# Decoder block in split single precision: x loaded later, late condition tiles sooner, another order at the layer seams

**Profiler page.** One profiled execution on the slowest core, in us unless ns is written; L12 is line 12 of the kernel. 1 busy time (PEld: TensorE's weight loads), 2 busy tenths in 40 slices (PEclk: granted clock), 3 DMA queues, 4 the chain that ended last, 5 costly groups with the idle time before them and its releaser, 6 DMA issues.

```text
span 1887.7 us, 21307 instructions
## 1 busy us (share of the span) xinstructions
PE 1860.7 (99%) x8392; PEld 1539.4 (82%) x8392; DVE 1304.8 (69%) x1355; ACT 859.3 (46%) x979; POOL 0.2 (0%) x4
## 2 busy tenths in 40 slices
PE   6999999999999999999999999999999999999998
PEld 5888888888888888888887888888888888888886
DVE  7998888888887887776655676666655554444464
ACT  6555543333444444645543446444443334444443
POOL 0000000000000000000000000000000000000000
PEclk9999999999999999999999999999999999999999
DMA  9998889998898897685454566777765665556563
GB/s 383 415 415 331 331 337 373 371 357 347 333 349 340 341 350 280 262 319 210 141 183 145 201 239 216 260 280 278 257 210 193 195 190 191 189 190 212 189 194 139
DMA packets 117890, 506.61 MB, mean 268 GB/s; under 512 B 13728, under 2 KB 13984, under 8 KB 98464
## 3 DMA queue, kind: packets, MB, share of 16 engines
q1 hardware_dynamic: 117792, 505.27, 73.4%
HBM read 503.10 MB, written 2.12 MB: 268 GB/s over the span
## 4 chain that ended last, share of the span: by engine, by line
PE 97%; DVE 1%; DMA 1%; ACT 1%; SPq 0%; issue 0%; DVEq 0%; ACTq 0%
PE banks L1117 31%; PE banks L1119 31%; PE banks L1118 31%; PE banks L1150 1%; DMA ada_early<-w_ada_tiles 1%; PE banks L1171 0%; PE banks L1184 0%; PE banks L1224 0%; ACT scratch L750 0%; DVE w_lo L861 0%; PE banks L1195 0%; PE banks L1212 0%; PE banks L1203 0%; DVE scratch L873 0%; ACT scratch L703 0%
## 5 line engine op out<-in xcount | busy, mean ns | idle before, releaser
L861 DVE TENSOR_TENSOR w_lo<-w_raw,w_hi 128x1024 fp32r<-128x1024 f32 x652 | 794.4, 1223 | 490.3 <-ACT w_hi L652 489.5
L652 ACT CAST w_hi<-w_raw 128x1024 fp32r<-128x1024 f32 x652 | 684.9, 1052 | 965.5 <-PE banks L1119 913.0
L1117 PE MATMUL banks<-w_hi,x_split 128*128 128x512 f32 x1776 | 700.1, 394 | 3.2 <-DVE x_split L980 2.5
L1119 PE MATMUL banks<-w_hi,x_split 128*128 128x512 f32 x1776 | 692.8, 390 | 0.0
L1118 PE MATMUL banks<-w_lo,x_split 128*128 128x512 f32 x1776 | 691.9, 390 | 0.0
L1117 PEld LDWEIGHTS banks<-w_hi,x_split 128*128 128x128 f32 x1776 | 333.8, 188 | 72.8 <-issue 3.8
L1119 PEld LDWEIGHTS banks<-w_hi,x_split 128*128 128x128 f32 x1776 | 333.7, 188 | 70.5
L1118 PEld LDWEIGHTS banks<-w_lo,x_split 128*128 128x128 f32 x1776 | 334.0, 188 | 67.3
L1117 PE MATMUL banks<-w_hi,hidden 128*128 128x512 f32 x704 | 274.3, 390 | 0.0
L1119 PE MATMUL banks<-w_hi,hidden 128*128 128x512 f32 x704 | 273.9, 389 | 0.0
L1118 PE MATMUL banks<-w_lo,hidden 128*128 128x512 f32 x704 | 273.9, 389 | 0.0
(11 more groups left out here) (132 smaller groups left out, 631.0 us busy)
## 6 DMA issues: line engine op xcount, KB each, us to landing
w_raw<-w_chunks SPq DMA_DIRECT2D x656, 512.0 KB, 4.2
ada_raw<-w_ada_tiles SPq DMA_DIRECT2D x102, 1024.0 KB, 6.1
ada_early<-w_ada_tiles SPq DMA_DIRECT2D x32, 1024.0 KB, 9.2
ada_raw_low<-w_ada_tiles SPq DMA_DIRECT2D x10, 1024.0 KB, 6.4
gate_row<-gate_rows SPq DMA_DIRECT2D x3, 1024.0 KB, 5.5
residual<-x_t SPq DMA_DIRECT2D x2, 1024.0 KB, 8.0
out_t<-residual SPq DMA_DIRECT2D x4, 512.0 KB, 3.1
table<-tables SPq DMA_DIRECT2D x1, 1664.0 KB, 9.4
```

Source lines behind the costliest of these rows:

```text
L652: nc.scalar.copy(w_parts(c)[0], raw[:, c % RING, :]).then_inc(hi_ready, 1)
L861: nc.vector.tensor_tensor(lo, raw[:, c % RING, :], hi.bitcast(F32), ALU.subtract).then_inc(lo_ready, 1)
L1117: nc.tensor.matmul(o, x_hi, hi, start=(first and k == k0), stop=False, skip_group_check=True)
L1119: ins = nc.tensor.matmul(o, x_lo, hi, start=False, stop=(last and k == k0 + KC - 1), skip_group_check=True)
```

**Timings so far.**

| what | value |
|---|---|
| time, median of 3 (range) | 1889.64 us (1889.35 to 1891.22) |
| profiled execution, its own time | 1889.64 us |
| its span in the profile | 1887.7 us |
| TensorE products, busy | 1860.7 us (99% of the span) |
| TensorE weight loads, busy | 1539.4 us (82%) |
| VectorE busy | 1304.8 us (69%) |
| ScalarE busy | 859.3 us (46%) |
| read from memory | 503.10 MB, mean 268 GB/s |
| GB/s in the first four fortieths of the span (47 us each) | 383, 415, 415, 331 |
| TensorE's waits, as inferred: longest | 11.9 us for the first scaled x, 3.3 us for the table, 2.5 us for the first split x |

**Task.**

```python
def reference(x, c, w_ada, b_ada, g_ffn1, w1_gate, w1_up, w1_down, g_mix, w_in, w_out,
              g_ffn2, w2_gate, w2_up, w2_down, g_final):
    b = x.shape[0]                       # x: (1, 256, 2048), float32 throughout
    for l in range(DEPTH):               # DEPTH = 1, D_FF = 5632
        ada = (jax.nn.silu(c) @ w_ada[l] + b_ada[l]).reshape(b, N_ADA, 1, D_MODEL)
        sh1, sc1, gt1, sh2, sc2, gt2, sh3, sc3, gt3 = [ada[:, i] for i in range(N_ADA)]
        h = _modulate(_rmsnorm(x, g_ffn1[l]), sh1, sc1)
        x = x + 0.5 * gt1 * _swiglu(h, w1_gate[l], w1_up[l], w1_down[l])
        h = _modulate(_rmsnorm(x, g_mix[l]), sh2, sc2)
        x = x + gt2 * _token_mix(h, w_in[l], w_out[l])
        h = _modulate(_rmsnorm(x, g_ffn2[l]), sh3, sc3)
        x = x + 0.5 * gt3 * _swiglu(h, w2_gate[l], w2_up[l], w2_down[l])
    return _rmsnorm(x, g_final)
```

**Change tried.** Six places differ. In the opening, x is loaded behind the second and third condition tile instead of ahead of them, and VectorE takes three dot products instead of two before the reciprocal of the root. ScalarE's list of the opening has two high parts at other places. The first two late condition tiles are issued together ahead of chunk 50 (`OPEN_W`) instead of at chunks 54 and 56, and the pace of the dot products behind the opening starts two chunks earlier. At the seams, VectorE splits unit 5 before it norms quarters 4 to 7, and TensorE turns units 3 and 4 ahead of the third chunk, and unit 5 ahead of the fourth, instead of behind them.

```diff
-ADA_PACE = ((OPEN_W + 2, 0), (MARKS["in"] - 8, 82), (MARKS["in"] + 6, 82), (MARKS["in"] + 33, 91),
+ADA_PACE = ((OPEN_W, 0), (MARKS["in"] - 8, 82), (MARKS["in"] + 6, 82), (MARKS["in"] + 33, 91),
...
-        put(c0 + 4, *units("split_x", 3, 4), *units("xn", 4, 5), *units("split_x", 5), *units("xn", 6, 7), *units("mod", 6, 7))
+        put(c0 + 4, *units("split_x", 3, 4, 5), *units("xn", 4, 5, 6, 7), *units("mod", 6, 7))
...
-    order = [("ada", 0), ("ada", 1), ("inverse", 0), ("ada", 2), ("ada", 3), ("scale", 0), ("w", 0), ("low", 0)]
+    order = [("ada", 0), ("ada", 1), ("ada", 2), ("inverse", 0), ("ada", 3), ("scale", 0), ("w", 0), ("low", 0)]
...
+            early_tile(1)
+            early_tile(2)
             for t in range(2):
                 sp.dma_start(xs[:, t, :], x_in[:, t, :]).then_inc(x_in_sem[t], 16)
-            for i in range(1, EARLY):
-                early_tile(i)
+            early_tile(3)
...
             for i in range(LATE):
-                late.setdefault(OPEN_W + 4 + 2 * i, []).insert(0, ADA_EARLY + i)
+                late_tile(ADA_EARLY + i)
...
             keep_x(1)
             w_hi(0)
             modulate_first(0)
+            w_hi(1)
             normed_first(2)
-            w_hi(1)
             keep_x(2)
             keep_x(3)
             w_hi(2)
             normed_first(3)
-            w_hi(3)
             keep_x(4)
             keep_x(5)
+            w_hi(3)
             keep_x(6)
             keep_x(7)
...
                     for i in range(TAIL):
                         if t == 0:
                             pe.wait_ge(lo_ready, g.first + i + 1)
+                            if i == 2:
+                                turn_unit(n, 3)
+                                turn_unit(n, 4)
+                            elif i == 3:
+                                turn_unit(n, 5)
                         if (t, 2 * i) in [unit[:2] for unit in UNITS]:
                             pe.wait_ge(mod_ready, unit_count((n, [unit[:2] for unit in UNITS].index((t, 2 * i)))))
                         product_chunk(g.first + i, halves(xsp), KC * i, 2 * g.side, i == 0, False, (t,))
-                        for u in ({2: (3, 4), 3: (5,)} if t == 0 else {0: (6,), 1: (7,), 2: (8,), 3: (9,)}).get(i, ()):
-                            turn_unit(n, u)
+                        if t == 1:
+                            turn_unit(n, 6 + i)
```

**After the run.** Run time went up by 0.56%.

The changed kernel takes 1900.92 us (median of five runs, 1899.79 to 1901.29) against 1889.64 us before, a ratio of 1.0056 (95% interval 1.0043 to 1.0068): 11.3 us slower. The profiled execution has a span of 1898.7 us, against 1887.7. One of the ten executions of the experiment with only the queue's wait took 6154.72 us and is left out of its ratio and interval; the median given there, 1891.03, is of all ten, and that of the other nine is 1890.89.

The account below looks back on a forecast made before the run. TensorE, with next to no idle time from its first product, was taken to set the end. Opening 2.6 plus seams 2.4 made 5.0, less a little for slack 4.8 us: 1894.4 us, between 1891.0 and 1897.5.

Parts of the forecast that it names:

- a later opening: From the start to TensorE's first product: x behind two more 1 MB tiles makes that product 2.6 us later.
- new waits in the two seams: Between layers: TensorE waits for normed x at two places, together 1.2 us a seam, 2.4 us in all.
- the lead of the weight ring: At chunk 50: a lead of up to four chunks, 2.7 us each, should hide the late tiles issued together.
- the earlier pace of the dot products: Behind the opening: the late tiles' earlier pace was said to change no load; no time was added for it.
- The first wait: Seam, third chunk: TensorE waits about 0.8 us for the second half's normed x; some 0.3 comes back.
- The second wait: Seam, the normed quarter turned at 766.69: written after unit 5's split, so TensorE waits another 0.7 us or so.
- The other side: Opening and seams: seam waits fall into slack and 1.9 us comes back, about 1890.3 us; within 0.2% had chance 0.33.
- the low clock of the first products: Opening: 0.43 us a matmul for 3 us; in the opposing case it goes with the later start, giving back 1.9.

**Why the prediction was right in its direction and wrong in its size.**

The prediction was 1894.4 us, at most 1897.5 (against 1889.64 before), from a later opening (2.6 us) and new waits in the two seams (2.4 us). The kernel took 1900.92.

**Main cause, and the step that failed.** The prediction said that the two late condition tiles, issued together ahead of chunk 50, should hide behind the lead of the weight ring, up to four chunks of 2.7 us. They do not. That edit alone, in the kernel before, took it from 1890.02 to 1896.28 us, and the changed kernel with that edit undone took 1894.17 in place of 1900.92. So it is 6.3 to 6.7 of the 11.3 us, and without it the forecast of 1894.4 would have been met. It also said that the earlier pace of the dot products changes no load. It does, as the load of the third late tile was issued two chunks earlier (5.4 us, beside TensorE's list), but no wait came of it.

What happens there has three parts. First, the queue was blocked: the tiles go where the turned x lies until its last pair is modulated, so the one queue that issues all loads waits for that. In the changed kernel it issued nothing from 150 to 161.33 us, and the memory engines moved 0 GB/s from 158 to 162. With the tiles at their old places, chunks 50 to 54 were issued ahead of the first tile, which then went out at 161.24 without a wait, as the last pair had been modulated by 158.0. Second, 2 MB then stand ahead of the 0.5 MB of chunk 50: at the 415 GB/s of the profile page 2.6 MB take 6.3 us; chunk 50 was issued at 162.18 and could be cast at 169.88, 7.7 us later. The Trainium skill, in "DMA: Bandwidth & Descriptors", section "Queues, rings and completion order", says that each DMA engine consumes the descriptors of a ring in ring order. This trace agrees: chunk 50, issued behind both tiles, took 7.7 us to be there, where it took 3.3 us in the kernel whose queue was blocked in the same way with no tile ahead of it. Third, the lead was not four chunks there. In the kernel before, VectorE finished the low part of chunk 50 at 160.8 us, and TensorE took it up at 164.64: 3.8 us, not 10.9. VectorE had run at 95% of the time from 40 to 140 us, with dot products between the low parts, and the low parts of chunks 41 to 50 were ready 3.1 to 5.6 us ahead of TensorE. Nor does the ring give 10.9 us of finished low parts later on: ScalarE casts a chunk only when TensorE is done with the one four before, and at chunks 52 to 54, where it waited for just that, the lead was 5.6 us. A low part that is 8.0 us later than before, the later opening set aside, less 3.8 us of lead leaves the wait of 4.1 us in the changed kernel (8.3 us later and a wait of 4.4 with the edit alone).

The blocked queue alone doesn't make this cost. With the queue blocked in the same way but the tiles behind chunks 54 and 56, chunk 50 was cast at 162.86 instead of 167.80 us, chunk 50 lost 0.5 us, and the kernel took 1891.03, 1.0 us slower than before (the interval of the ratio, 0.9995 to 1.0015, includes no change at all). The 2 MB without the block were not run. An estimate from the rows before says that they alone would not make it either: chunk 49's data was there at 155.01, 2.6 MB behind it at 415 GB/s are there at 161.3, and cast and subtraction (1.05 and 1.2 us) end at about 163.6, 1 us ahead of TensorE at 164.64. By this it takes both, the block and the bytes.

**The low clock behind the wait** was not in the prediction's sum. Up to the wait TensorE ran at a granted clock of 1.00 (2.4 GHz). Idle from 168 to 172, it began at full speed and after four products fell to 0.50 (1.2 GHz), a product every 0.43 us instead of 0.23, until 176.3: 1.75 us more on top of the 4.1. The prediction counted a wait as its own length only. The shorter waits brought no low clock: behind one of 0.4 us and one of 1.2 us, in the kernel with only the blocked queue, and behind those of the seams the granted clock stayed at 1.00. In the Trainium skill, "TensorE: Matmul & The Clock Gate", section "HAM oscillation — how this bites in real kernels" tells of the same thing: a wait for a load after which the engine's next products start at the slower clock. The trace agrees in kind, with 0.50 behind the wait, but here the first four products still started at full speed.

**The opening was right, within the runs' spread.** The prediction said 2.6 us: x is loaded behind two more tiles of 2.5 us each, and 2.4 of the 5 come back as the reciprocal no longer stands behind a dot product. With only this in the kernel before, the first product came 2.40 us later and the kernel took 2.4 us more (1892.46, interval 0.6 to 4.2 us). The changed kernel's trace has the first product 2.18 us later and the second chunk 3.4. The difference lies in how many products of the first chunk run 0.43 us apart, which differs between traces of one and the same opening: with the late tiles put back and the rest of the change kept, the second chunk came 2.5 us later, and with the old opening it came between 0.25 us earlier and 0.92 us later than in the trace before.

**The seams were right in kind, and near in size.** Foreseen were two waits a seam, 0.8 and 0.7 us, net 1.2. Measured were 0.94 and 0.44 us, net 0.9 in each seam by the trace, or 2.3 us for both by the medians of the seams' change alone (1892.37). The first wait is that TensorE now turns the second half's units ahead of the third chunk, when its normed x isn't written yet. The second wait was mis-sized, 0.7 instead of 0.44. The split of unit 5 moved up by 1.1 us as foreseen: it ended at 768.23 us before and at 776.32 in the changed kernel, where the seam had begun 9.20 us later. But TensorE itself came to that turn about 0.4 us later than it would have without the first wait, and the sum left that out; with it, the prediction's own numbers give 0.4 (767.57 for the normed quarter, less 766.69 and 0.5). Of the 1.4 us of waits in the first seam 0.4 came back, not 0.3. So that the forecast of 2.4 us for both seams lies next to the medians' 2.3 is partly luck, as the trace shows 1.9.

**The other side** that was named, seams without a cost and the low clock of the first products vanishing with the later start, did not come: the seams had their waits, and after the change the products of the first chunk still started 0.43 us apart. Its 1.9 us for that clock was also too much: 3 us of products 0.43 apart instead of 0.23 cost 1.4.

**Not tried.** ScalarE's new order in the opening was not run by itself. It did not move the first product, which started at 27.57 us with it (the whole change without the late tiles) and at 27.54 without it (x later alone). The three other parts add up to 11.0 of the 11.3 us, so that nothing of it or of the earlier pace of the dot products shows, though each part is known to about 2 us only.

**What to carry to other kernels.**

A load that has to wait for its place holds up everything behind it in the same queue: look at what the queue would have issued in that time, and add the bytes of the waiting load to the delay of the first one behind it. Here the kernel with the block alone was 1.0 us slower, within its interval the same as before, and the one with 2 MB released ahead of the next chunk as well was 6.3 us slower. Read the lead of a ring at that very place, as the time from the producer's end to the consumer's start (3.8 us here), not from its number of slots (10.9 us). And a wait of some 4 us on TensorE can cost more than itself: here 1.75 us more, nearly all of it at the 1.2 GHz level.

**What was not expected of the hardware.**

The granted clock fell only after TensorE had resumed: in the changed kernel the first four products behind the wait of 4.1 us started 0.23 to 0.34 us apart, and the following eight 0.39 to 0.43; with the late tiles' edit alone it was the first three, 0.23 to 0.37. The low stretch in the opening lies differently in runs of the same opening: the second chunk started at 30.34, 31.26, 30.39 and 30.09 us, although the first product started within 0.5 us in all four (25.14, 24.84, 25.30, 25.08). The new opening shows the same: the second chunk at 33.70 us in the changed kernel and at 32.80 with the late tiles put back, from a first product at 27.32 and 27.57. A difference of about 1 us in an opening can't be read from one trace of each kernel.
